# First loads split over two queues, and identity transposes at each change of part, in a hybrid GLA and Conformer block

## The chip, the cores and the metric

The kernel runs on the 8 cores of one Trainium2 chip. Each core computes its own 256 of the 2048 positions, and nothing is exchanged between cores. The metric is the device time, in microseconds, of the slowest core.

## The reference, cut to what matters

One layer: RMSNorm, one input projection, a gated linear attention (GLA) part and a Conformer convolution part side by side, an output projection, then a squared-ReLU MLP and a last RMSNorm.

```python
xn = rmsnorm(h, norm1_g[l])
proj = jnp.einsum('bsd,de->bse', xn, w_in[l])
k = proj[..., OFF_K:OFF_V]          # 256 columns
z = proj[..., OFF_A:OFF_C]          # 16 columns, the low-rank decay
...                                 # q, v, g, conv columns, GLA, convolution, w_out
hn = rmsnorm(h, norm2_g[l])
ff = jnp.square(jax.nn.relu(jnp.einsum('bsd,df->bsf', hn, w_mlp_in[l])))
h = h + jnp.einsum('bsf,fd->bsd', ff, w_mlp_out[l])
return rmsnorm(h, final_norm_g)
```

The change touches only the start: the product of a core's own 256 positions with the k and z columns (272 columns) of `w_in`.

## The kernel before, in words

All products are fp32 by splitting: an operand becomes a high part (`hi`, rounded) and a low part (`lo`, the rest), and `three_products` (lines 112 to 115) adds three matmuls. The order of the work on each engine is written out by hand, and the engines are tied together by semaphores.

**The first six loads.** SyncE (SP) loads the array `first` into `first_raw` in six parts (lines 469 to 471). The inner dimension of 1024 is cut into 8 blocks k of 128, and `PART_AT = (0, 1, 2, 4, 6, 7, 8)` says that the parts hold the blocks 0, 1, 2 to 3, 4 to 5, 6 and 7. For each block a part holds 272 columns of weights (`kz_raw`) and 288 columns of the core's transposed input with its halo (`xo_raw`). The parts are here called p0 to p5: p0 is 284 KB, p1, p4 and p5 are 280 KB each, p2 and p3 560 KB each. Each part has a semaphore of its own, `first_ld[i]`. Behind them in SP's program stand three weight units of 512 KB (`load_unit`, line 452: q 0, q 1 and the first "gate" unit), two loads of `own_nat` (line 475), one of `halo_nat`, and then `load_unit(3)` (the first "in" unit), which waits until the low part of unit q 0 is made (line 449), since it takes its buffer.

**Making the operands.** For each part VectorE (DVE) casts the weights to `own_kz_hi` (line 1203), GpSimd (POOL) makes `own_kz_lo` (line 584; DVE does it for the last part, line 1206), ScalarE (ACT) makes `xo_hi` for each block (line 775), and DVE makes `xo_lo` for each block (line 1210). ACT begins with a load of its function table (line 771). Behind these DVE makes the low parts of the weight units q 0, q 1 and "in" 0 (line 1032), and ACT their high parts (line 673).

**TensorE.** 16 transposes of the identity (`WARM_UPS`, line 1587) run ahead of all else. Then for each block k there are 6 matmuls (two tiles of 128 positions, three products each, line 1596), 48 in all, here called the kz product. Before a block TensorE waits for `own_kz_lo` of its part and `xo_lo` of the block (lines 1589 to 1593). Behind it stand q 0 (from line 1605), q 1, "gate" 0, "in" 0 and then the broadcast of the row scales (line 1618).

Of the kernel before, what the change touches and what calls it, by code (L numbers as in the profile page):

```python
# [46 lines left out]
KT = D_MODEL // P  # L47
# [32 lines left out]
PART_AT = (0, 1, 2, 4, 6, 7, 8)  # L80
PARTS = len(PART_AT) - 1
KX = KZ + XO
B_WARM, WARM_UPS = 1, 16
EXP_LN = "natural_log_exp_and_others"


# [1 line left out]
B_Q, B_RSTD, B_ZT, B_KT = 2, 3, 4, 5  # L88
# [23 lines left out]
def three_products(nc, out, w_hi, w_lo, x_hi, x_lo, first, last):  # L112
    nc.tensor.matmul(out, w_hi, x_hi, start=first, stop=False)  # L113
    nc.tensor.matmul(out, w_hi, x_lo, start=False, stop=False)  # L114
    return nc.tensor.matmul(out, w_lo, x_hi, start=False, stop=last)  # L115
# [25 lines left out]
def hybrid_block(nc, x_nat, x_tr, first, w_units, w_up_rows, columns, gain2, gain_f, out):  # L141
    with ExitStack() as ctx:
        place = {}

        def sb(name, shape, dt=F32):
            tile = ctx.enter_context(nc.sbuf_tensor(name, shape, dt))
            size = math.prod(shape[1:]) * (2 if dt == BF16 else 4)
            place[name] = nc.sbuf_base - -(-size // 32) * 32
            return tile

        def over(tile, name, shape, dt=F32, skip=0):
            return nc.alloc_sbuf_tensor_at(name, shape, dt, offset=place[tile] + skip)

        def sem(name):
            return ctx.enter_context(nc.semaphore(name))
# [21 lines left out]
        first_raw = over("xt_hi", "first_raw", [P, KT + KT * KX])  # L177
# [56 lines left out]
        ident = sb("ident", [P, P])  # L234
# [29 lines left out]
        acc = ctx.enter_context(nc.psum_tensor("acc", [P, 8, 512], F32))  # L264


        first_ld = [sem(f"first_ld{i}") for i in range(PARTS)]
# [145 lines left out]
        first_k = first_raw[:, KT:].rearrange("p (k c) -> p k c", c=KX)  # L413
        kz_raw, xo_raw = first_k[:, :, 0:KZ], first_k[:, :, KZ:KX]

        def part(i):

            return slice(PART_AT[i], PART_AT[i + 1])

        def part_of(k):  # L420

            return max(i for i in range(PARTS) if PART_AT[i] <= k)

        def cols(k, w=P):
            return slice(k * w, (k + 1) * w)

        def tile_of(n):

            return NP - 1 - n
# [14 lines left out]
        @block.sync  # L444
        def _(sp):
            def load_unit(u):

                if u >= RING:
                    sp.wait_ge(w_lo_ok[u % RING], u // RING)
                name, i = UNIT_NAMES[u]  # L450
                src = w_units[STORED_AT["v" if name == "v_again" else name, i]]
                sp.dma_start(w_raw[:, u % RING, :], src).then_inc(w_ld[u % RING], 16)

            def load_prefix(n):

                if n >= 2:
                    sp.wait_ge(xt_lo_ok, n - 1)
                else:
                    sp.wait_ge(own_sq, TT)
                sp.dma_start(xt_raw[:, n % 2, :], x_tr[tile_of(n)]).then_inc(xt_ld[n % 2], 16)  # L460
                if n >= XN_RAW:
                    sp.wait_ge(xn_lo_ok, n - XN_RAW + 1)
                elif n >= 2:
                    sp.wait_ge(ke_ok, TT)
                else:
                    sp.wait_ge(wk_lo_ok, KT)
                sp.dma_start(xn_raw[:, n % XN_RAW, :], x_nat[tile_of(n)]).then_inc(xn_ld[n % XN_RAW], 16)

            for i in range(PARTS):
                c = slice(KT + PART_AT[i] * KX if i > 0 else 0, KT + PART_AT[i + 1] * KX)  # L470
                sp.dma_start(first_raw[:, c], first[:, c]).then_inc(first_ld[i], 16)
            for u in range(RING):
                load_unit(u)
            for t in range(TT):
                sp.dma_start(own_nat[:, t, :], x_nat[NP + t]).then_inc(own_ld[t], 16)
            sp.dma_start(halo_nat[0:HALO, :], x_nat[NP - 1, P - HALO:P, :]).then_inc(own_ld[TT], 16)
            for u in range(RING, RING + 2):
                load_unit(u)
            sp.dma_start(w_up_raw[0:Z_ROWS, :], w_up_rows).then_inc(consts_ld, 16)
            sp.dma_start(const_cols[:, :], columns).then_inc(consts_ld, 16)  # L480
            first_g = UNIT_AT["g", 0]
            for u in range(RING + 2, first_g):
                load_unit(u)
            load_prefix(0)
            load_prefix(1)
            for u in range(first_g, first_g + RING):
                load_unit(u)
            for n in range(2, NP):
                load_prefix(n)
            for u in range(first_g + RING, first_g + 2 * RING):  # L490
                load_unit(u)

            sp.wait_ge(xt_lo_ok, NP)
            sp.wait_ge(tap_ok, NTAPS)
            for u in range(first_g + 2 * RING, UNIT_AT["out", OUT_ORDER[4]]):
                load_unit(u)
            sp.dma_start(g2_row[:, :], gain2.broadcast_to([P, D_MODEL])).then_inc(g2_ld, 16)
            for t in range(TT):
                sp.dma_start(h_sb[:, t, :], x_nat[NP + t]).then_inc(res_ld, 16)
            for u in range(UNIT_AT["out", OUT_ORDER[4]], UNIT_AT["up", 8]):  # L500
                load_unit(u)

            sp.wait_ge(ht_lo_ok, 2 * TT)
            sp.dma_start(gf_row[:, :], gain_f.broadcast_to([P, D_MODEL])).then_inc(gf_ld, 16)
            for u in range(UNIT_AT["up", 8], NU):
                load_unit(u)
            for t in range(TT):
                for b, ready in enumerate((fin_a, fin_v)):
                    sp.wait_ge(ready, t + 1)
                    sp.dma_start(out[t * P:(t + 1) * P, cols(b, 512)], hn[:, t, cols(b, 512)]).then_inc(out_st, 16)  # L510
            sp.wait_ge(out_st, 16 * 2 * TT)

        @block.gpsimd
        def _(pool):
# [66 lines left out]
            for i in range(PARTS - 1):  # L581
                pool.wait_ge(okz_hi, i + 1)
                c = part(i)
                nc.gpsimd.tensor_tensor(own_kz_lo[:, c, :], kz_raw[:, c, :], own_kz_hi[:, c, :].bitcast(F32),
                                        ALU.subtract).then_inc(okz_lo, 1)
# [80 lines left out]
        def _(act):  # L666
# [101 lines left out]
                nc.scalar.activation(kd_hi[:, n % 2, :], acc[:, B_K[n % 2], 0:KEY], ACT.Copy).then_inc(kd_hi_ok, 1)  # L768


            nc.scalar.preload_act_table_set(EXP_LN)

            for k in range(KT):
# [228 lines left out]
        def _(dve):  # L1002
# [197 lines left out]
            for i in range(PARTS):  # L1200
                c = part(i)
                dve.wait_ge(first_ld[i], 16)
                nc.vector.tensor_copy(own_kz_hi[:, c, :], kz_raw[:, c, :]).then_inc(okz_hi, 1)
                if i == PARTS - 1:
                    dve.wait_ge(okz_hi, PARTS)
                    nc.vector.tensor_tensor(own_kz_lo[:, c, :], kz_raw[:, c, :], own_kz_hi[:, c, :].bitcast(F32),
                                            ALU.subtract).then_inc(okz_last, 1)
                for k in range(PART_AT[i], PART_AT[i + 1]):
                    dve.wait_ge(xo_hi_ok, k + 1)
                    nc.vector.scalar_tensor_tensor(out=xo_lo[:, k, :], in0=xo_raw[:, k, :], scalar=g1_first[:, k:k + 1],  # L1210
                                                   in1=xo_hi[:, k, :].bitcast(F32), op0=ALU.mult,
                                                   op1=ALU.subtract).then_inc(xo_lo_ok, 1)
# [249 lines left out]
        def _(pe):  # L1462
# [123 lines left out]
            for n in range(WARM_UPS):  # L1586
                nc.tensor.transpose(acc[:, B_WARM + n // 4, cols(n % 4)], ident[:, :], ident[:, :])
            for k in range(KT):
                if part_of(k) < PARTS - 1:
                    pe.wait_ge(okz_lo, part_of(k) + 1)  # L1590
                else:
                    pe.wait_ge(okz_last, 1)
                pe.wait_ge(xo_lo_ok, k + 1)
                for t in range(TT):
                    c = slice(HALO + t * P, HALO + (t + 1) * P)
                    ins = three_products(nc, acc[:, B_KZ[t], 0:KZ], xo_hi[:, k, c], xo_lo[:, k, c],
                                         own_kz_hi[:, k, :], own_kz_lo[:, k, :], k == 0, k == KT - 1)
                    if k == KT - 1:
                        ins.then_inc(okz_pe, 1)
# [19 lines left out]
            for t in range(TT):  # L1619
                c = slice(HALO + t * P, HALO + (t + 1) * P)  # L1620
# [7 lines left out]
            for t in range(TT):  # L1628
                for a in range(PAIRS):
                    c = slice(a * OWN + t * P, a * OWN + (t + 1) * P)  # L1630
# [15 lines left out]
            for i in range(4):  # L1646
                hi, lo = weights("v", i)
                for t in range(TT):
                    c = slice(HALO + t * P, HALO + (t + 1) * P)
# [80 lines left out]
            for i in range(4):  # L1730
                hi, lo = weights("v_again", i)
                for k in range(2):
                    kk = 2 * i + k
                    pe.wait_ge(mt_lo_ok, kk + 1)
                    for a in range(PAIRS):
                        c = slice(k * 512 + a * 2 * DV, k * 512 + (a + 1) * 2 * DV)
# [211 lines left out]
```

## Time and profile before

| what | value |
|---|---|
| median of the runs before | 415.49 us (415.14 to 415.55, 3 runs) |
| time of the profiled execution | 415.0 us |
| span of its slowest core (core 2) | 413.3 us |
| spans of the 8 cores | 411.2 to 413.3 us |
| TensorE busy in the span | 395.0 us (96%) |
| VectorE, ScalarE, GpSimd busy | 271.5, 256.5, 176.3 us |

The span runs from the first to the last instruction of a core; the time of the execution is 1.7 us longer. Durations in the rows below come from this one execution. TensorE's ends are modelled, so starts are the safer figures. The granted clock (PEclk) is 1.00 for 2.4 GHz and 0.50 for 1.2 GHz; ahead of the first record of the clock, in the first 6 to 8 us, the column holds 1.00 whatever the speed was, and there the distance between matmuls tells it.

### The profile page before, as it was taken

What the parts mean: (1) busy time and instruction counts of PE and PEld (TensorE: products, weight loads), DVE (VectorE), ACT (ScalarE), POOL (GpSimd) and SP (SyncE); (2) the same over time, 40 slices, a digit from 0 to 9 for tenths busy, and PEclk for the clock granted to TensorE, in tenths of its full rate; (3) what the DMA queues carried; (4) which work ended last, traced back from release to release, by engine and by line L of the source; (5) the groups of instructions that cost most, each with busy time, mean ns of one, the idle gap of its engine ahead of it and who ended that gap; (6) DMA issues with size and microseconds to landing.
All of it is one profiled execution on the core that took longest, in us unless ns stands there. A gap on an engine that the chain in (4) does not pass through costs nothing.

```text
span 413.3 us, 7027 instructions; the slowest of 8 cores (411.2 to 413.3 us)
## 1 busy us (share of the span) xinstructions
PE 395.0 (96%) x2566; PEld 356.1 (86%) x2566; DVE 271.5 (66%) x529; ACT 256.5 (62%) x418; POOL 176.3 (43%) x146
## 2 busy tenths in 40 slices
PE   5899989799999999999999999999999999999993
PEld 5899978598889999988787999999999888888882
DVE  3827999878899989868466666776768322332324
ACT  3567887778988876389464667566566444433434
POOL 3595383377878888400002323322224233223324
PEclk9699999989999999999999999999999999999998
DMA  8973596244445521245933476646565566666522
GB/s 192 309 225 126 166 294 216 101 154 153 155 152 159 156 96 51 93 163 178 282 111 129 128 252 210 191 157 202 183 180 180 184 198 195 197 198 192 178 103 102
DMA packets 20188, 71.20 MB, mean 172 GB/s; under 512 B 2249, under 2 KB 2458, under 8 KB 20154
## 3 DMA queue, kind: packets, MB, share of 16 engines
q1 hardware_dynamic: 20154, 70.75, 54.1%
q8 instruction: 21, 0.34, 0.4%
q14 instruction: 13, 0.11, 0.1%
HBM read 69.69 MB, written 1.05 MB: 171 GB/s over the span
## 4 chain that ended last, share of the span: by engine, by line
PE 73%; DVE 12%; ACT 6%; DMA 3%; issue 3%; POOL 1%; SPq 0%; POOLq 0%; ACTq 0%; DVEq 0%
PE acc L113 22%; PE acc L115 22%; PE acc L114 22%; DVE w_lo L1032 2%; ACT w_hi L673 2%; DMA first_raw<-first 2%; DMA w_raw<-w_units 1%; DVE probs L1117 1%; PE acc L1832 1%; DVE qe L1082 1%; PE acc L1756 1%; PE acc L1755 1%; ACT xn_hi L718 1%; DVE ke L1102 1%; POOL w_lo L524 1%
## 5 line engine op out<-in xcount | busy, mean ns | idle before, releaser
L673 ACT ACTIVATE w_hi<-w_raw 128x1024 fp32r<-128x1024 f32 x94 | 99.0, 1058 | 84.7 <-PE acc L115 73.4
L1032 DVE TENSOR_TENSOR w_lo<-w_raw,w_hi 128x1024 fp32r<-128x1024 f32 x65 | 80.9, 1251 | 75.1 <-ACT w_hi L673 74.9
L524 POOL TENSOR_TENSOR w_lo<-w_raw,w_hi 128x1024 fp32r<-128x1024 f32 x29 | 71.8, 2476 | 132.7 <-ACT w_hi L673 132.7
L113 PE MATMUL acc<-hT_hi,w_hi 128*128 128x256 f32 x240 | 68.0, 283 | 0.0
L115 PE MATMUL acc<-hT_hi,w_lo 128*128 128x256 f32 x240 | 67.9, 283 | 0.0
L114 PE MATMUL acc<-hT_lo,w_hi 128*128 128x256 f32 x240 | 67.9, 283 | 0.0
L1020 DVE SCALAR_TENSOR_TENSOR acc<-u_sb,const_cols,acc 128x256 f32<-128x256 f32 x116 | 50.9, 481 | 0.0
L113 PE MATMUL acc<-w_hi,ff_hi 128*128 128x512 f32 x128 | 49.8, 389 | 0.0
L114 PE MATMUL acc<-w_lo,ff_hi 128*128 128x512 f32 x128 | 49.8, 389 | 0.0
L115 PE MATMUL acc<-w_hi,ff_lo 128*128 128x512 f32 x128 | 49.8, 389 | 0.0
L114 PEld LDWEIGHTS acc<-hT_lo,w_hi 128*128 128x128 f32 x240 | 46.1, 192 | 0.0
L115 PEld LDWEIGHTS acc<-hT_hi,w_lo 128*128 128x128 f32 x240 | 46.1, 192 | 0.0
L113 PEld LDWEIGHTS acc<-hT_hi,w_hi 128*128 128x128 f32 x240 | 46.1, 192 | 0.0
L551 POOL TENSOR_TENSOR xt_lo<-xt_raw,xt_hi 128x1024 fp32r<-128x1024 f32 x14 | 34.6, 2469 | 14.4 <-ACT xt_hi L710 14.4
L1416 DVE TENSOR_TENSOR ff_lo<-ff,ff_hi 128x256 fp32r<-128x256 f32 x32 | 28.5, 891 | 15.3 <-ACT ff_hi L966 15.3
L559 POOL TENSOR_TENSOR xn_lo<-xn_raw,xn_hi 128x1024 fp32r<-128x1024 f32 x14 | 33.7, 2407 | 9.5 <-ACT xn_hi L718 8.5
L113 PE MATMUL acc<-wk_hi,xt_hi 128*128 128x272 f32 x112 | 33.6, 300 | 1.0 <-POOL xt_lo L551 1.0
L115 PE MATMUL acc<-wk_hi,xt_lo 128*128 128x272 f32 x112 | 33.1, 296 | 0.0
L114 PE MATMUL acc<-wk_lo,xt_hi 128*128 128x272 f32 x112 | 33.0, 295 | 0.0
L113 PE MATMUL acc<-xo_hi,w_hi 128*128 128x288 f32 (+1 forms) x104 | 30.5, 293 | 0.0
L114 PE MATMUL acc<-xo_lo,w_hi 128*128 128x288 f32 (+1 forms) x104 | 30.2, 290 | 0.0
L115 PE MATMUL acc<-xo_hi,w_lo 128*128 128x288 f32 (+1 forms) x104 | 30.1, 290 | 0.0
(260 smaller groups left out, 895.8 us busy)
## 6 DMA issues: line engine op xcount, KB each, us to landing
w_raw<-w_units SPq DMA_DIRECT2D x94, 512.0 KB, 4.5
xt_raw<-x_tr SPq DMA_DIRECT2D x14, 512.0 KB, 3.7
xn_raw<-x_nat SPq DMA_DIRECT2D x14, 512.0 KB, 3.6
first_raw<-first SPq DMA_DIRECT2D x2, 560.0 KB, 8.0
own_nat<-x_nat SPq DMA_DIRECT2D x2, 512.0 KB, 14.2
h_sb<-x_nat SPq DMA_DIRECT2D x2, 512.0 KB, 10.3
out<-hn SPq DMA_DIRECT2D x4, 256.0 KB, 2.3
first_raw<-first SPq DMA_DIRECT2D x3, 280.0 KB, 9.0
```

The source lines that it names most:

```text
L113: nc.tensor.matmul(out, w_hi, x_hi, start=first, stop=False)
L114: nc.tensor.matmul(out, w_hi, x_lo, start=False, stop=False)
L115: return nc.tensor.matmul(out, w_lo, x_hi, start=False, stop=last)
L524: nc.gpsimd.tensor_tensor(w_lo[:, slot, :], w_raw[:, slot, :], w_hi[:, slot, :].bitcast(F32), ALU.subtract).then_inc(w_lo_ok[slot], 1)
L551: nc.gpsimd.tensor_tensor(xt_lo[:, i, :], xt_raw[:, i, :], xt_hi[:, i, :].bitcast(F32), ALU.subtract).then_inc(xt_lo_ok, 1)
L559: nc.gpsimd.tensor_tensor(xn_lo[:, i, :], xn_raw[:, n % XN_RAW, :], xn_hi[:, i, :].bitcast(F32), ALU.subtract).then_inc(xn_lo_ok, 1)
L673: nc.scalar.activation(w_hi[:, slot, :], w_raw[:, slot, :], ACT.Copy).then_inc(w_hi_ok, 1)
L718: nc.scalar.activation(xn_hi[:, n % 2, :], xn_raw[:, n % XN_RAW, :], ACT.Copy).then_inc(xn_hi_ok, 1)
L1020: nc.vector.scalar_tensor_tensor(out=dst, in0=src, scalar=cw_col[:, j, k:k + 1], in1=sums, op0=ALU.mult, op1=ALU.add).then_inc(tap_ok, 1)
L1032: nc.vector.tensor_tensor(w_lo[:, slot, :], w_raw[:, slot, :], w_hi[:, slot, :].bitcast(F32), ALU.subtract).then_inc(w_lo_ok[slot], 1)
L1082: ins = nc.vector.tensor_tensor(qe[:, lv, :, :].rearrange("p a (n s) -> p a n s", s=s), q4[:, :, :, 1, :], fac_half(1, lv, s), ALU.mult)
L1416: nc.vector.tensor_tensor(ff_lo[:, i, :], ff[:, i % 2, :], ff_hi[:, i, :].bitcast(F32), ALU.subtract).then_inc(ff_lo_ok, 1)
```

## The change

SP issues the loads of p0, p2 and p4 alone. ACT issues those of p1, p3 and p5 in its own queue, ahead of the load of its table. On TensorE, before the waits of the blocks 1, 2, 4 and 6 (those that begin a part, without block 0 and block 7), three transposes of the identity are put, 12 in all. They write the PSUM bank `B_ZT`, which is free then.

```diff
-B_WARM, WARM_UPS = 1, 16
+B_WARM, WARM_UPS, WARM_BETWEEN = 1, 16, 3
...
+        def load_part(queue, i):
+
+            c = slice(KT + PART_AT[i] * KX if i > 0 else 0, KT + PART_AT[i + 1] * KX)
+            queue.dma_start(first_raw[:, c], first[:, c]).then_inc(first_ld[i], 16)
+
...
-            for i in range(PARTS):
-                c = slice(KT + PART_AT[i] * KX if i > 0 else 0, KT + PART_AT[i + 1] * KX)
-                sp.dma_start(first_raw[:, c], first[:, c]).then_inc(first_ld[i], 16)
+            for i in range(0, PARTS, 2):
+                load_part(sp, i)
...
+            for i in range(1, PARTS, 2):
+                load_part(act, i)
             nc.scalar.preload_act_table_set(EXP_LN)
...
             for k in range(KT):
+                if 0 < k < KT - 1 and k in PART_AT:
+                    for n in range(WARM_BETWEEN):
+                        nc.tensor.transpose(acc[:, B_ZT, cols(n)], ident[:, :], ident[:, :])
                 if part_of(k) < PARTS - 1:
                     pe.wait_ge(okz_lo, part_of(k) + 1)
```

## Rows read from the trace of the kernel before

**Rows 1.** Spans and mean granted clock of three of the eight cores.
```profile
core 2: 413.3 us, clock 0.984
...
core 6: 411.2 us, clock 0.986
core 7: 412.5 us, clock 0.991
```

**Rows 2.** Timeline of TensorE, VectorE and ScalarE, core 2: start, duration, idle before.
```profile
2.11 3.68 PE L1587 MATMUL acc<-ident 128*128 128x128 f32 x16 [2.11 <-POOL head_cols L576]
...
5.47 0.56 PE L113 MATMUL acc<-own_kz_hi,xo_hi 128*128 128x272 f32 x1
...
6.97 0.44 PE L113 MATMUL acc<-own_kz_hi,xo_hi 128*128 128x272 f32 x1
...
7.40 0.29 PE L115 MATMUL acc<-own_kz_hi,xo_lo 128*128 128x272 f32 x1
...
7.78 0.29 PE L115 MATMUL acc<-own_kz_hi,xo_lo 128*128 128x272 f32 x1
9.21 0.96 ACT L775 ACTIVATE xo_hi<-first_raw 128x288 fp32r<-128x288 f32 x2 [3.56 <-DMA first_raw<-first]
...
9.78 2.03 DVE L1210 SCALAR_TENSOR_TENSOR xo_lo<-first_raw,xo_hi 128x288 fp32r<-128x288 f32 x2
10.68 1.49 ACT L775 ACTIVATE xo_hi<-first_raw 128x288 fp32r<-128x288 f32 x3 [0.51 <-DMA first_raw<-first]
...
11.53 0.57 PE L113 MATMUL acc<-own_kz_hi,xo_hi 128*128 128x272 f32 x1 [3.46 <-DVE xo_lo L1210]
...
15.94 0.51 DVE L1210 SCALAR_TENSOR_TENSOR xo_lo<-first_raw,xo_hi 128x288 fp32r<-128x288 f32 x1
...
18.82 0.28 PE L1605 MATMUL acc<-xo_hi,w_hi 128*128 128x256 f32 x1
```

**Rows 3.** Windows of core 2: busy us by engine, clock, DMA share, GB/s.
```profile
1.00:2.00 1.00, 0.00 (x0) 0.00 (x0) 0.00 (x0) 1.00 (x1) 0.76 (x10) 1.00 0.34 43
2.00:3.00 1.00, 0.89 (x4) 0.89 (x5) 0.00 (x0) 0.07 (x1) 0.78 (x6) 1.00 0.81 236
...
11.00:12.00 1.00, 0.47 (x2) 0.51 (x3) 1.00 (x3) 1.00 (x3) 0.07 (x1) 0.50 0.94 281
...
17.00:18.00 1.00, 1.00 (x8) 1.00 (x7) 1.00 (x2) 0.22 (x2) 0.00 (x0) 0.71 1.05 344
```

**Rows 4.** Line 1618 on cores 2, 6, 7: ns min, median, max; first and last start (us).
```profile
L1618 PE MATMUL acc<-diag,ones x2: 271/282/292, 31.0 to 31.1; 32*128 32x32 f32 x2
L1618 PE MATMUL acc<-diag,ones x2: 271/282/292, 29.5 to 29.6; 32*128 32x32 f32 x2
L1618 PE MATMUL acc<-diag,ones x2: 271/282/292, 30.4 to 30.6; 32*128 32x32 f32 x2
```

**Rows 5.** Core 7: line 1605, and TensorE's wait for weights (total, times, longest).
```profile
L1605 PE MATMUL acc<-xo_hi,w_hi x8: 277/282/282, 17.0 to 18.6; 128*128 128x256 f32 x8
...
PE acc L113 <- DVE w_lo L1032: 1.0, 1, 1.0
```

**Rows 6.** Timeline of core 2: the issue of the loads, and ScalarE's start.
```profile
0.79 1.28 ACT L771 ACT_TABLE_LOAD   x1 [0.79 <-PEq L1941]
...
0.79 2.87 SPq L471 DMA_DIRECT2D first_raw<-first  x6
...
3.86 0.54 ACT L775 ACTIVATE xo_hi<-first_raw 128x288 fp32r<-128x288 f32 x1 [1.79 <-DMA first_raw<-first]
...
5.12 0.54 ACT L775 ACTIVATE xo_hi<-first_raw 128x288 fp32r<-128x288 f32 x1 [0.72 <-DMA first_raw<-first]
```

**Rows 7.** Timeline of ScalarE, core 4: the work on p2 and on p3.
```profile
9.24 0.96 ACT L775 ACTIVATE xo_hi<-first_raw 128x288 fp32r<-128x288 f32 x2 [1.97 <-DMA first_raw<-first]
11.17 0.96 ACT L775 ACTIVATE xo_hi<-first_raw 128x288 fp32r<-128x288 f32 x2 [0.97 <-DMA first_raw<-first]
```

**Rows 8.** Chain that ended last, core 2: two transposes at full clock (start, us).
```profile
32.04 0.23 PE acc L1625 x2
```

## The prediction

> **What bounds the kernel now.** I read the cores first: core 2, the slowest, spans 413.3 us, core 6 411.2 and core 7 412.5 [rows 1]. The profiled execution took 415.0 us, 1.7 us beyond core 2's span and 0.49 us below the median of the runs, 415.49. Then I read the timeline of the first 20 us, the only stretch that the change touches. The reader is to see one hole on TensorE: its last matmul of block 1 starts at 7.78, and the next one starts at 11.53, after 3.46 us of idleness that VectorE's `xo_lo` ended [rows 2]. Behind that stands a transfer: ScalarE waited 3.56 us and VectorE began at the same moment, 9.21, when p2 had landed [rows 2].
>
> From there VectorE sets the pace. It works without a break from 9.21 to 16.45 (the start of its last `xo_lo`, 15.94, plus 0.51), which is 7.24 us of casts and low parts for p2 to p5 [rows 2]. p3 begins on ScalarE at 10.68, well before VectorE is through with p2 at 11.81 (9.78 plus 2.03) [rows 2]. So a later landing of p2 moves the end of this stretch by as much, while p3 has slack.
>
> The second thing to see is the clock. The matmuls of block 1 had sped up: three of them take from 7.40 to 7.78, 0.127 us each, against 1.50 us for the six from 5.47 to 6.97, 0.25 each [rows 2]. After the hole the granted clock is 0.50 (1.2 GHz) from 11 on and comes back to 2.4 GHz only between 17 and 18 [rows 3]. TensorE then needs 7.29 us, from 11.53 to 18.82, for the last 36 matmuls [rows 2]. On core 7 the next product begins at 17.0 instead [rows 5], so on core 2 the low clock, not the data, sets the end of the kz product.
>
> Does this start matter to the end? Core 6 reaches line 1618 at 29.5, core 2 at 31.0 [rows 4], and their spans differ by 2.1 us [rows 1]. A lead or lag of 1.5 us at 30 us is still there at the end, so I carry what happens up to line 1618 to the end one to one. Core 7 limits what can be won: it had the kz product done at 17.0, but then waited 1.0 us for a low part of weights [rows 5] and reached line 1618 at 30.4 [rows 4].
>
> **The loads.** Six loads leave SP in 2.87 us, 0.48 each [rows 6]. Three of them now leave ScalarE, 3 x 0.48 = 1.44 us, ahead of the table load of 1.28 us. ScalarE began at 0.79, so it is ready at 0.79 + 1.44 + 1.28 = 3.51, and its first work came at 3.86, when p0 had landed [rows 6]. I take zero for it; with 0.85 us for an issue instead of 0.48, it would be 1.1 us later than now and p0's work 0.8 us late, still inside the wait for p2. SP issues its weight units 1.44 us sooner, and they stand behind p4 in its queue, so they gain nothing while the transfers fill the engines.
>
> They do fill them: the DMA engines are busy 0.81 of 2 to 3 us and 0.94 of 11 to 12 [rows 3]. What two queues can add is the unused start, 0.66 us in the second from 1 to 2 and 0.19 in the next, at most 0.85 us of transfer time [rows 3]. What they take away is the order. Now p2 has 564 KB ahead of it and is through when 1124 KB are; if the two queues take turns, p2 and p3 run side by side, both through when 1684 KB are, p3's place today. That place is 1.47 us after p2's on core 2 (9.21 to 10.68) [rows 2] and 1.93 us on core 4 (9.24 to 11.17) [rows 7]. If instead SP's queue were served first, p2 would skip p1's 280 KB, and p1's work follows p0's by 5.12 - 3.86 = 1.26 us [rows 6]. So p2 moves by something between -1.26 - 0.85 = -2.1 us and +1.93 us. No row shows a second queue. I take turns as the nearest to a set of engines that is busy throughout, 1.47 us later, less 0.66 us of the empty second: **+0.8 us** for p2, and as much for VectorE's chain behind it.
>
> The Trainium skill ("DMA: Bandwidth & Descriptors", "Issuing engines are not separate DMA queues") speaks against this half of the change: loads started by different engines run on the same 16 DMA engines and interleave, and all that is saved is the time to issue them. By that rule alone p2 would be 1.47 us late and the sum 0.7 us larger.
>
> **The transposes.** 16 of them take 2.11 to 5.47 at the start, 0.21 us each at 1.2 GHz [rows 2]; two later ones at full clock take 0.23, 0.115 each [rows 8]. The six at blocks 1 and 2 fall before the wait for p2 and are hidden by it: 6 x 0.21 = 1.3 us lies in a hole of 3.46; without that cover they would cost 0.7 to 1.3. The six at blocks 4 and 6 are not hidden on core 2, where TensorE runs without a wait from 11.53 to 18.82. At the low clock they cost 6 x 0.21 = 1.26. If the low clock lasts as long after the restart as now, the work that they displace runs at full clock behind it, and they cost 6 x 0.115 = **0.7 us**. I take that, with 0 (a core that waits for data anyway) and 1.26 as ends. That they shorten the low clock is possible and is a rival below: three of them fill 0.35 us of a hole of over 3.
>
> **The sum.** TensorE restarts 0.8 us later, at 12.3, and ends the kz product at 18.82 + 0.8 + 0.7 = 20.3 on the slowest core. q 0, q 1, "gate" and "in" follow as now, 12.2 us to line 1618 (18.82 to 31.0), which becomes 32.5. Weights are not late: VectorE makes the low part of "in" 0.8 us later, and core 7's limit of 30.4 becomes about 31.2. Span 413.3 + 1.5 = 414.8, 416.5 against the profiled 415.0; against the median **417.0 us**.
>
> **Rivals.** (1) *p2 comes earlier and the hole closes.* If the two queues move more at the start, or p2 passes p1, p2 lands before 8 us, and TensorE waits some 1.5 us less. Then the clock holds as on core 7, the kz product ends at 17.0 or sooner, and the transposes fall into short waits. The limit is then the weights: line 1618 at 30.4 as on core 7 or 29.5 as on core 6 [rows 4], 0.6 to 1.5 us gained, 414.9 to 414.0, middle 414.4. It decides at p2's landing: below about 8.5 us this wins. For it: 0.85 us of engines unused at the start. Against it: the engines are full after that.
>
> (2) *Nothing measurable.* p2 is 0.8 us late, but the transposes hold the clock. TensorE then follows the data, 17.8 instead of 17.0, earlier than core 2's 18.82 by 1.0, and the weights put line 1618 at about 31.2: some 415.5. For it: the matmuls sped up on core 2 after only 1.7 us of matmuls (5.47 to about 7.2) that followed 16 transposes, while after the restart the low clock lasted some 6 us [rows 2, 3]; so transposes seem to count for the clock. Against it: 0.35 us of work in a hole of 3. The Trainium skill ("TensorE: Matmul & The Clock Gate", "Part 4: PE-mode transpose") says that the full clock does not engage for transposes; by that this rival would fall and its chance go to the forecast.
>
> (3) *The upper ends.* p2 1.93 us late and the six transposes 1.26: +3.2 us, 418.7.
>
> **How the numbers follow.** The forecast has 0.44, rival 1 0.32, rival 2 0.17, rival 3 0.07. About 0.2% (0.83 us) is what a measurement of this kernel can tell from no change: below 414.66 is faster, above 416.32 slower. The forecast and rival 3 are slower but for 0.02; rival 1 is faster but for 0.03; rival 2 is the same. That gives 0.29, 0.22, 0.49. The forecast's own range is 416.2 to 417.8 (p2 by 0.3 to 1.3, transposes 0.4 to 1.0). The range goes from 414.0, the best of rival 1, to 418.2, halfway towards rival 3.
>
> **What would show it.** Right: ScalarE's work on p2 starts at about 10.0 and within 0.5 us of p3's being there; the hole ahead of block 2 stays above 3 us; the clock is 0.50 behind it; line 1605 starts after 19.5 on the slowest core and line 1618 after 32. Wrong: p2's work starts before 9, the first `xo_lo` of p2 ends before 11, or the clock stays at 1.00 through the hole.

## The result and the profile after

The changed kernel takes 418.25 us (median of 4 runs, 417.95 to 418.47) against 415.37 for the kernel before in the same comparison: ratio 1.0063, 95% interval 1.0049 to 1.0078. It is slower, by 2.9 us of the medians where the prediction had 1.5. All eight spans are longer than the longest before (413.3), and the slowest core is another one. The view of the cores, after:

```profile
core 1: 413.7 us, clock 0.988
core 2: 415.5 us, clock 0.984
...
core 5: 416.2 us, clock 0.988
```

The timeline of core 5, the slowest, after (start, duration, engine, line, operation, idle before it and what ended that; as in [rows 2] and [rows 6]):

```profile
0.79 1.37 ACTq L419 DMA_DIRECT2D first_raw<-first  x3
...
2.19 1.28 ACT L777 ACT_TABLE_LOAD   x1 [2.19 <-issue]
...
7.80 0.96 ACT L781 ACTIVATE xo_hi<-first_raw 128x288 fp32r<-128x288 f32 x2 [4.32 <-DMA first_raw<-first]
...
9.40 0.57 PE L113 MATMUL acc<-own_kz_hi,xo_hi 128*128 128x272 f32 x1 [3.62 <-DVE xo_lo L1216]
...
11.92 2.67 ACT L781 ACTIVATE xo_hi<-first_raw 128x288 fp32r<-128x288 f32 x6 [3.16 <-DMA first_raw<-first]
...
14.24 0.36 PE L113 MATMUL acc<-own_kz_hi,xo_hi 128*128 128x272 f32 x1 [0.50 <-DVE xo_lo L1216]
...
15.82 0.49 PE L1597 MATMUL acc<-ident 128*128 128x128 f32 x3
...
16.59 0.39 PE L113 MATMUL acc<-own_kz_hi,xo_hi 128*128 128x272 f32 x1 [0.28 <-POOL own_kz_lo L588]
...
18.67 0.51 DVE L1216 SCALAR_TENSOR_TENSOR xo_lo<-first_raw,xo_hi 128x288 fp32r<-128x288 f32 x1
...
19.10 4.57 DVE L1038 TENSOR_TENSOR w_lo<-w_raw,w_hi 128x1024 fp32r<-128x1024 f32 x2
...
19.31 3.28 POOL L528 TENSOR_TENSOR w_lo<-w_raw,w_hi 128x1024 fp32r<-128x1024 f32 x1 [0.22 <-ACT w_hi L677]
...
20.15 0.28 PE L1614 MATMUL acc<-xo_hi,w_hi 128*128 128x256 f32 x1
```

Four things are to be seen. **The issue is free:** ScalarE is ready at 3.47 (2.19 plus 1.28) and its first data come at 7.80. **The loads land late and in lumps:** p0 and p1 are both there at 7.80, and p2 to p5 are all there by the time ScalarE reaches them, from 11.92 on without a break (`x6`). **VectorE works without a break behind p2**, as before: from 11.92 to 19.18 (18.67 plus 0.51) it takes 7.26 us, where [rows 2] give 7.24. q 0 starts 0.97 us later, at 20.15. **The hole has moved:** 3.62 us of idleness now stand ahead of block 0 and only 0.50 ahead of block 2. The matmuls of blocks 0 and 1 are 0.225 us apart (1.2 GHz). From 14.24 on they follow at 2.4 GHz with waits of 0.50 and 0.28; behind p2 the low clock doesn't bound this core. Cores 0, 1 and 7 are like it, with q 0 0.96 to 0.98 us behind VectorE's last operand; on 2, 3, 4 and 6 it comes 1.8 to 1.9 us behind, since matmuls behind the hole run at 1.2 GHz there.

Its neighbour core 4 got its first loads at 4.47, and p2 2.4 us sooner than core 5 (timeline of ScalarE, after):

```profile
4.47 0.96 ACT L781 ACTIVATE xo_hi<-first_raw 128x288 fp32r<-128x288 f32 x2 [0.99 <-DMA first_raw<-first]
9.55 1.81 ACT L781 ACTIVATE xo_hi<-first_raw 128x288 fp32r<-128x288 f32 x4 [4.12 <-DMA first_raw<-first]
```

This holds in every pair of neighbours, (0, 1), (2, 3), (4, 5), (6, 7): work on p0 starts at 4.5 to 5.1 on cores 1, 2, 4 and 6 and at 6.9 to 8.5 on 0, 3, 5 and 7; work on p2 at 9.6 to 10.3 and 11.4 to 12.2 (before: 8.7 to 9.2 on all eight). The windows of cores 4 and 5, after, show it in the last column, GB/s (the columns are those of [rows 3]):

```profile
3.00:4.00 1.00, 1.00 (x7) 1.00 (x6) 0.00 (x0) 0.48 (x1) 0.00 (x0) 1.00 1.10 403
...
3.00:4.00 1.00, 1.00 (x7) 1.00 (x6) 0.00 (x0) 0.47 (x1) 0.00 (x0) 1.00 1.04 235
```

In the same microsecond before, the two cores moved 277 and 283 GB/s. The engines of both are busy throughout (1.10 and 1.04 after); the bytes are not shared evenly. The other pairs are alike after: 262 and 356 GB/s on cores 0 and 1, 347 and 232 on 2 and 3, 360 and 208 on 6 and 7.

The broadcast of the row scales, line 1618 before and 1627 now, answers to [rows 4]; core 5, then core 2, after:

```profile
L1627 PE MATMUL acc<-diag,ones x2: 271/282/292, 33.2 to 33.3; 32*128 32x32 f32 x2
L1627 PE MATMUL acc<-diag,ones x2: 271/282/292, 31.4 to 31.5; 32*128 32x32 f32 x2
```

The slowest core is 2.2 us later here than the slowest before (31.0), but its span is 2.9 us longer. Core 2 is 0.4 us later here and its span 2.2 us longer. So something is lost a second time behind this line. Windows of core 2 over the start of the loop over the earlier positions, before and then after (clock is the third figure from the end):

```profile
82.00:84.00 2.00, 2.00 (x13) 2.00 (x12) 1.84 (x6) 1.97 (x6) 2.00 (x2) 0.61 0.48 160
84.00:86.00 2.00, 2.00 (x11) 2.00 (x10) 0.81 (x2) 0.90 (x1) 1.56 (x2) 0.54 0.76 213
86.00:88.00 2.00, 2.00 (x13) 1.70 (x12) 1.37 (x6) 0.38 (x1) 1.37 (x1) 1.00 0.37 152
```

```profile
82.00:84.00 2.00, 1.26 (x5) 1.26 (x6) 1.96 (x6) 1.94 (x5) 1.98 (x2) 0.50 0.13 16
84.00:86.00 2.00, 2.00 (x11) 2.00 (x10) 1.84 (x5) 2.00 (x4) 1.79 (x3) 0.50 0.67 246
86.00:88.00 2.00, 2.00 (x11) 2.00 (x10) 0.05 (x1) 0.15 (x1) 1.77 (x1) 0.50 0.83 252
```

Near 77 to 82 us TensorE waits in both kernels for the tiles `la_lo` (1.5 us) and `z3T` (0.4) and for `xt_lo`, the low part of the third tile of earlier positions (0.8 to 1.0), and then the granted clock falls to 0.50 (1.2 GHz). On core 2 this low stretch is over by 86 us before and not by 88 after. From the broadcast to the first matmul of the up projection a core takes 193.5 to 194.0 us with the shorter stretch and 194.3 to 195.9 with the longer one. Before, one core of eight had the longer one; after, six of eight, core 5 among them (194.8). Cores 2 and 6, with 195.7 and 195.9, also have a wait for ScalarE's `v_sb` on the way; the waits of core 2 from 32 to 75 us, after (total, times, longest):

```profile
PE acc L113 <- ACT v_sb L853: 0.8, 1, 0.8
```

### The profile page after: what moved, and what is told of

It reads as the page before. It is cut to its first block, busy times and chain, and to the rows that moved or that the text cites. A ratio compares the mean times of both kernels' runs of the same rounds, so it can differ in the third digit from the quotient of the medians.

```text
span 416.2 us, 7051 instructions; the slowest of 8 cores (413.7 to 416.2 us)
## 1 busy us (share of the span) xinstructions
PE 396.7 (95%) x2578; PEld 356.7 (86%) x2578; DVE 274.1 (66%) x529; ACT 256.2 (62%) x418; POOL 177.6 (43%) x146
## 4 chain that ended last, share of the span: by engine, by line
PE 71%; DVE 16%; ACT 5%; issue 3%; DMA 3%; POOL 1%; POOLq 0%; SPq 0%; ACTq 0%; DVEq 0%
PE acc L113 22%; PE acc L115 22%; PE acc L114 22%; DVE w_lo L1038 4%; DMA first_raw<-first 3%; DVE fac L1074 1%; ACT w_hi L677 1%; DVE xo_lo L1216 1%; DVE probs L1123 1%; PE acc L1841 1%; DVE qe L1088 1%; PE acc L1765 1%; PE acc L1764 1%; ACT xn_hi L722 1%; DVE wk_lo L1253 1%
## 5 line engine op out<-in xcount | busy, mean ns | idle before, releaser
L1038 DVE TENSOR_TENSOR w_lo<-w_raw,w_hi 128x1024 fp32r<-128x1024 f32 x65 | 84.0, 1298 | 68.9 <-ACT w_hi L677 68.7
L528 POOL TENSOR_TENSOR w_lo<-w_raw,w_hi 128x1024 fp32r<-128x1024 f32 x29 | 72.9, 2515 | 130.1 <-ACT w_hi L677 130.1
L115 PE MATMUL acc<-xo_hi,w_lo 128*128 128x288 f32 (+1 forms) x104 | 30.1, 289 | 0.0
```

The lines of the kernel that those rows point to most:

```text
L528: nc.gpsimd.tensor_tensor(w_lo[:, slot, :], w_raw[:, slot, :], w_hi[:, slot, :].bitcast(F32), ALU.subtract).then_inc(w_lo_ok[slot], 1)
L1038: nc.vector.tensor_tensor(w_lo[:, slot, :], w_raw[:, slot, :], w_hi[:, slot, :].bitcast(F32), ALU.subtract).then_inc(w_lo_ok[slot], 1)
```

## The experiments

Each ratio is to the kernel before on the same chip in the same batch. Its median was 415.52 us for the first four runs, 418.74 for the next four and 414.89 for the last three, so only ratios are compared across batches.

**One part alone: the queues.** The changed kernel without the twelve transposes.

```diff
-                if 0 < k < KT - 1 and k in PART_AT:
-                    for n in range(WARM_BETWEEN):
-                        nc.tensor.transpose(acc[:, B_ZT, cols(n)], ident[:, :], ident[:, :])
```

> The changed kernel without its 12 transposes: the two queues alone. Theory (the two queues take turns, so p2 lands with p3, and VectorE's chain of 7.24 us begins later): ScalarE's work on p2 starts at 9.5 to 12.2 us on the eight cores, with p3's blocks right behind it without a wait, as in the changed kernel, and the time is 417.5 to 418.5, within 0.5 us of the changed kernel's 418.25. Rival (the transposes carry the loss): 416 or less. Beside it: in each pair of neighbouring cores one has p0 and p1 before 5.5 us and the other only at 7 to 8.5 us, also without the transposes, if it comes from the two queues.

Ratio 1.0051 (1.0034 to 1.0067): nearly the whole loss. The uneven pairs are there as well, without a transpose: ScalarE's work on p0 starts at 4.75 us on core 1 and at 6.21 on core 0, that on p2 at 9.72 and 10.79. (The profiled run, 415.97 us, was the lowest of its eight.)

**The other part alone: the transposes.** The kernel before with the twelve transposes and one queue.

```diff
+                if 0 < k < KT - 1 and k in PART_AT:
+                    for n in range(WARM_BETWEEN):
+                        nc.tensor.transpose(acc[:, B_ZT, cols(n)], ident[:, :], ident[:, :])
```

> The kernel before with the 12 transposes and all six loads in SP's queue. Theory (the queues carry the loss): p2's work starts at 8.7 to 9.3 us as before, time 415.2 to 416.0. By the prediction's own price of the six transposes on a core at the low clock (0.7, at most 1.26): 416.1 to 416.6. Rival (they hold the clock through the hole ahead of block 2): granted clock 1.00 from 10 to 17 us on all cores, time 414.4 to 415.0.

Ratio 1.0005 (0.9992 to 1.0018): nothing that can be measured, in either direction. The windows of core 2 show why a gain at the start would not arrive:

```profile
11.00:12.00 1.00, 1.00 (x10) 1.00 (x9) 0.87 (x2) 0.80 (x3) 0.84 (x1) 1.00 0.90 306
82.00:84.00 2.00, 2.00 (x11) 2.00 (x10) 1.84 (x6) 2.00 (x5) 1.92 (x3) 0.50 0.83 254
84.00:86.00 2.00, 2.00 (x11) 2.00 (x10) 0.50 (x2) 0.60 (x1) 1.63 (x2) 0.50 0.68 209
```

Here the clock was 1.00 behind the hole (0.50 before, [rows 3]), and the core reached the broadcast at 29.1 instead of 31.0. But on the way TensorE then waited for what it had not waited for before, or less (waits of core 2 from 32 to 75 us),

```profile
PE acc L113 <- ACT v_sb L847: 0.9, 1, 0.9
...
PE acc L113 <- DVE w_lo L1032: 0.4, 1, 0.4
```

and the low stretch near 80 us was the longer one, so that at the up projection the core was later than before (225.7 against 225.0). In this profile seven of eight cores had the longer stretch. The clock was 1.00 from 12 to 13 us on cores 0, 2, 5 and 6 and 0.50 on 1, 3, 4 and 7; before it was 1.00 on 1 and 7 and 0.96 on 3. Three transposes don't settle which.

**The second queue used later.** Two queues, no transposes; ScalarE issues p1, p3 and p5 behind its work on p0, at 4 to 5 us.

```diff
-            for i in range(1, PARTS, 2):
-                load_part(act, i)
             nc.scalar.preload_act_table_set(EXP_LN)
...
+                if k == 0:
+                    for i in range(1, PARTS, 2):
+                        load_part(act, i)
```

> Two queues without transposes, but ScalarE issues p1, p3 and p5 only behind its work on p0, at about 4.5 us. Theory (turns): p0 alone lands at 3.8 to 4.5 on all cores, p2 runs ahead of p1 and p3 and lands by 9.2 or sooner; p1, needed first by TensorE, lands at 7 to 9; time 415 to 417, at least 1 us below the changed kernel. Rival (a second queue is slow by itself, or ScalarE's issuing costs): 418 or more, and p0 late on every other core.

A miss: ratio 1.0151 (1.0126 to 1.0177). p0 did land evenly, at 3.8 to 5.0 us on all cores. But p1, issued at 4.70 on core 5, was there only at 13.89 (timeline of ScalarE):

```profile
4.69 0.54 ACT L779 ACTIVATE xo_hi<-first_raw 128x288 fp32r<-128x288 f32 x1 [2.62 <-DMA first_raw<-first]
4.70 1.87 ACTq L419 DMA_DIRECT2D first_raw<-first  x3
13.89 1.39 ACT L779 ACTIVATE xo_hi<-first_raw 128x288 fp32r<-128x288 f32 x3 [8.67 <-DMA first_raw<-first]
```

The DMA view of core 5 from 8 to 12 us and then from 12 to 16 (packets, MB, share; q1 is SP's queue, q10 ScalarE's):

```profile
q1 hardware_dynamic: 276, 0.97, 79.2%
q10 hardware_dynamic: 102, 0.23, 23.1%
...
q10 hardware_dynamic: 186, 0.64, 49.0%
q1 hardware_dynamic: 188, 0.68, 48.1%
```

From 4 to 8 us ScalarE's queue moved nothing; from 8 to 12 it got a fifth of the bytes, and only from 12 on as many as SP's. So two queues that are both full get about the same bytes here, but the one that started while the other was deep got there late (p1's blocks start at 12.9 to 13.9 us on all eight cores). Why it starts so slowly stays open.

**Finer parts.** The kernel before with p2 cut into two loads.

```diff
-PART_AT = (0, 1, 2, 4, 6, 7, 8)
+PART_AT = (0, 1, 2, 3, 4, 6, 7, 8)
```

> The kernel before with p2 cut in two (parts at blocks 0, 1, 2, 3, 4, 6, 7, 8; seven loads in SP's queue): block 2 no longer waits for block 3's bytes. If VectorE's chain behind p2's landing sets the end of the kz product: the first work on block 2 starts some 1 us sooner (8.0 to 8.6 instead of 8.7 to 9.2), the product ends 0.6 to 1 us sooner, time 414.5 to 415.0. If the low clock or the weights behind set it: 415.2 to 415.6.

Ratio 1.0005 (0.9990 to 1.0021): no difference, although ScalarE's work on block 2 starts 0.8 to 2 us earlier (6.9 on core 0, 8.5 on core 4). So in the kernel before an earlier p2 gains nothing; by the expectation, the low clock or the weights behind set the time there.

**p1 alone in the second queue.** The kernel before; ScalarE issues p1, SP the other five. This tells the order of the loads from a second queue as such.

```diff
+                if i != 1:
...
+                    sp.dma_start(first_raw[:, c], first[:, c]).then_inc(first_ld[i], 16)
...
+            act.dma_start(first_raw[:, c1], first[:, c1]).then_inc(first_ld[1], 16)
             nc.scalar.preload_act_table_set(EXP_LN)
```

> One edit to the kernel before: ScalarE issues p1 in its own queue, SP keeps p0, p2, p3, p4 and p5; no transposes. Theory (the two queues share the engines by turns, and what costs is only that p3 then shares with p2): here p1 has the same bytes ahead of p2 as before, p0 + p1 + p2 = 1124 KB are through at the same time, p2's work starts at 8.7 to 9.3 as before on every core, and the time is that of before within 0.8 us (415 to 416.3). Rival (a second queue at the start costs in itself, by the uneven split between neighbouring cores): p0 and p1 land at 6 to 8 us on one core of each pair, p2's work there starts after 10, and the time is 416.5 to 418.

Ratio 0.9992 (0.9979 to 1.0004): the theory's side. Timeline of ScalarE, core 0 and then core 2:

```profile
6.59 0.96 ACT L778 ACTIVATE xo_hi<-first_raw 128x288 fp32r<-128x288 f32 x2 [4.08 <-DMA first_raw<-first]
8.77 0.96 ACT L778 ACTIVATE xo_hi<-first_raw 128x288 fp32r<-128x288 f32 x2 [1.23 <-DMA first_raw<-first]
...
4.87 0.96 ACT L778 ACTIVATE xo_hi<-first_raw 128x288 fp32r<-128x288 f32 x2 [2.36 <-DMA first_raw<-first]
7.86 0.96 ACT L778 ACTIVATE xo_hi<-first_raw 128x288 fp32r<-128x288 f32 x2 [2.03 <-DMA first_raw<-first]
```

The pairs are uneven for p0 and p1 again (6.59 and 4.87). But p2, with the same 1124 KB ahead of and in it as before, starts at 7.7 to 9.0 on all cores, and nothing is lost. So a second queue, and the uneven landing of p0 and p1, cost nothing by themselves here. What is left of the change is that p3 shares the engines with p2 (p5 was moved back too, but stands behind p3).

**Holding the clock in the hole.** The kernel before, one queue, with 24 transposes ahead of block 2.

```diff
+                if k == 2:
+                    for n in range(24):
+                        nc.tensor.transpose(acc[:, B_ZT, cols(n % 4)], ident[:, :], ident[:, :])
```

> One edit to the kernel before: 24 transposes of the identity stand on TensorE ahead of its block 2, one queue for the loads. Theory (the low clock behind the hole of 3.5 us is a cost on the cores where it drops, and three transposes are too few to keep it): 24 take 2.8 us of the hole at 0.115 each, the granted clock stays 1.00 from block 1 to q 0 on nearly all cores, q 0 starts at 16.5 to 17.5 everywhere instead of 17.0 to 18.8; then the weights limit, line 1612 and its like come at 29.0 to 30.0, and the time is up to 1 us lower (414.4 to 415.5). Rival (transposes don't count for the clock): it drops all the same, the 24 take 5 us at 0.21 and overrun the hole by 1.5 us, and the time is 416.5 to 417.5.

Ratio 0.9977 (0.9964 to 0.9991), faster. Timeline of TensorE, core 2:

```profile
8.58 2.78 PE L1591 MATMUL acc<-ident 128*128 128x128 f32 x24
11.12 0.37 PE L113 MATMUL acc<-own_kz_hi,xo_hi 128*128 128x272 f32 x1
11.32 0.29 PE L114 MATMUL acc<-own_kz_lo,xo_hi 128*128 128x272 f32 x1
11.45 0.28 PE L115 MATMUL acc<-own_kz_hi,xo_lo 128*128 128x272 f32 x1
```

The 24 take 2.78 us, 0.116 each, and block 2 follows with no wait, its matmuls 0.13 apart: 2.4 GHz. They take 2.78 us on all eight cores, the granted clock is 1.00 from there to q 0, and q 0 starts at 16.5 to 17.0 (before 17.0 to 18.8). The rule of the Trainium skill that the prediction cited ("TensorE: Matmul & The Clock Gate", "Part 4: PE-mode transpose") is that the full clock does not engage for transposes; here a clock that had risen was kept by them, and the measurement decides. It even rose with nothing else ahead: on core 4 of the changed kernel the 16 at the start were all that TensorE had run, and its first matmuls, from 6.08 us on, were 0.127 apart from the second one on.

**Holding the clock near 80 us.** The kernel before with 12 transposes in the wait for `la_lo`, behind two other waits that free their bank, and 8 ahead of the third tile's keys. `hold(n)` issues n transposes of the identity.

```diff
+                if n == 2:
+                    hold(8)
                 if n < NP:
                     prefix_k(n)
...
+                if n == 1:
+                    pe.wait_ge(probs_ok, TT * SELECTS)
+                    pe.wait_ge(upd_ok, 1)
+                    hold(12)
```

> One edit to the kernel before: 12 transposes of the identity on TensorE in the wait of 1.5 us for la_lo of the first tile (near 77 us) and 8 in the wait of 1.0 us ahead of the third tile's keys (near 80 us); nothing at the start is changed. Theory (the clock falls to 0.50 for 3.4 or 6.8 us behind these waits, and what a core gains or loses at 30 us is blurred by which of the two it gets): the granted clock stays 1.00 through 76 to 90 us on all cores, the way from line 1618 to the line of the up projection, 193.8 us with the shorter low stretch, becomes 192.2 to 193 on all cores, and the time is 414 to 415. Rival (transposes don't hold the clock there, or the loop is paced by VectorE and ScalarE and not by TensorE): 193.8 or more stays and the time is 415 to 416.5.

Ratio 0.9947 (0.9931 to 0.9963), more than expected. Windows of core 2:

```profile
82.00:84.00 2.00, 2.00 (x16) 2.00 (x17) 2.00 (x6) 1.94 (x5) 2.00 (x1) 1.00 0.59 158
84.00:86.00 2.00, 2.00 (x16) 1.87 (x15) 1.84 (x8) 1.35 (x4) 1.58 (x4) 1.00 0.48 158
```

The clock is 1.00 from 76 to 90 us on all eight cores; the rows count 32 matmuls in these four microseconds, where those above count 24 in the kernel before and 16 in the changed one. From the broadcast to the up projection it takes 193.2 to 194.0 us. That is not the 192.2 to 193 expected; this chip granted only 0.81 for some stretches (30 to 35 us on core 0, for one), which may be why. The run with p1 alone, on the same chip, took 194.6 to 196.5.

**Both holds, one queue.**

> Both edits of the two runs before it (24 transposes ahead of block 2, 12 and 8 near 77 and 80 us), one queue. Theory: the gains add, 413.3 to 414.8. Rival: neither holds the clock, 416 to 418.

Ratio 0.9932 (0.9913 to 0.9952): the gains add (0.23% and 0.53% make 0.76%, measured 0.68%). This version beats both kernels.

**Both holds with the two queues.** The changed kernel, 24 transposes instead of three ahead of block 2 (the three ahead of blocks 1, 4 and 6 stay), and the 12 and 8.

> The changed kernel with its two queues, but 24 transposes instead of three ahead of block 2, and the 12 and 8 near 77 and 80 us. Theory (the loss of the changed kernel is p2's late landing and VectorE's chain behind it, no matter what the clock does): a good part of the loss stays although the clock is held near 80 us; ratio to before 0.997 to 1.000, that is 0.4 to 0.7% above the one-queue kernel with the same two holds (0.993). Rival (the loss was the low clock): ratio 0.991 to 0.995, as with one queue.

Ratio 1.0019 (1.0004 to 1.0035), above both ranges: 0.7 to 0.9% more than one queue with the holds (0.9932; 0.9948 in the same batch, there with the finer parts of the next run). It does not decide between the two, for on the late cores the 24 transposes stood in no wait. Timeline of TensorE and VectorE, core 1:

```profile
13.55 3.17 PE L1597 MATMUL acc<-ident 128*128 128x128 f32 x24
...
17.99 0.51 DVE L1216 SCALAR_TENSOR_TENSOR xo_lo<-first_raw,xo_hi 128x288 fp32r<-128x288 f32 x1
...
21.74 0.28 PE L1614 MATMUL acc<-xo_hi,w_hi 128*128 128x256 f32 x1
```

TensorE's wait stood ahead of block 0 here (4.27 us), blocks 0 and 1 ran at 1.2 GHz, and the 24 transposes held up block 2, whose operands were made by 13.1. From block 1 to the broadcast the trace shows no wait of TensorE. q 0 starts 3.2 us behind VectorE's last operand (2.2 to 2.6 on cores 3, 4 and 7), against 0.9 to 1.1 on the early cores. So 1.2 to 2.2 us of the lag of the late cores came from TensorE's own work behind the late p0, and not from p2. An estimate from these rows: with 1.0 us, core 1 would start q 0 at 19.5 and reach the broadcast 12.2 us later, at 31.7, still behind the 28.5 to 30.1 of one queue with the holds in this batch. The view of the cores:

```profile
core 0: 410.3 us, clock 0.996
core 1: 414.4 us, clock 0.995
core 2: 410.6 us, clock 0.998
core 3: 412.9 us, clock 0.991
```

One core of each pair got its loads at 4.5 to 4.7 us (0, 2, 5 and 6) and spans 410.2 to 410.7; the other one at 6.6 to 8.5, and spans 412.9 to 414.4. With the clock held near 80 us what is late at the broadcast stays late, whatever made it late: line 1627 on core 0 and on core 1,

```profile
L1627 PE MATMUL acc<-diag,ones x2: 271/282/292, 29.5 to 29.6; 32*128 32x32 f32 x2
L1627 PE MATMUL acc<-diag,ones x2: 271/282/292, 33.9 to 34.0; 32*128 32x32 f32 x2
```

is 4.4 us apart, and the spans 4.1. On all cores the way from there to the up projection is 192.3 to 193.1 us, against 193.9 to 195.2 in the changed kernel as it is, in the same batch.

**Both holds and finer parts, one queue.**

> One queue, both holds (24; 12 and 8), and p2 cut in two, so that block 2 can begin earlier. Theory (with the clock held, what limits line 1618 and its like is the weights behind the loads, so an earlier block 2 gains nothing): ratio 0.992 to 0.995, the same as without the cut (0.993). Rival (with the clock held the kz product follows the loads): 0.990 to 0.992.

Ratio 0.9948 (0.9931 to 0.9965): the theory's side, no gain from the cut. The way from the broadcast to the up projection is 192.3 to 193.0 us here as well.

**The changed kernel again**, in the last batch.

> The changed kernel unaltered, to stand beside the others in the same batch. Both theories: ratio 1.004 to 1.008 as in the comparison of the two kernels (1.006).

Ratio 1.0076 (1.0047 to 1.0106), as before. Again one core of a pair is late (p0 at 5.08 and 6.55 on cores 0 and 1, 6.35 and 4.76 on 2 and 3), but not the same ones. The core that is last at the broadcast, at 33.0, is core 3, which got p0 early. TensorE there:

```profile
12.85 0.57 PE L113 MATMUL acc<-own_kz_hi,xo_hi 128*128 128x272 f32 x1 [3.95 <-DVE xo_lo L1216]
```

Its p2 came at 10.54; behind the hole of 3.95 us the matmuls are 0.226 apart (1.2 GHz) up to 18.8 us, and q 0 starts at 20.87. On the next three at the broadcast, cores 4, 1 and 6 (32.0 to 32.4), block 2 also restarts at 1.2 GHz.

## Why the prediction was right in direction and short in size

**p2 lands with p3, and VectorE's chain follows.** Right, and it is the cause: p1 alone in the second queue costs nothing (0.9992), the two queues without transposes cost 1.0051, and p2 and p3 are there together on all eight cores, with VectorE's last operand at 16.8 to 19.4 us instead of 15.9 to 16.5. How much of the loss would stay with the clock held everywhere, the run with both holds doesn't tell. The rule of the Trainium skill that the prediction cited ("DMA: Bandwidth & Descriptors", "Issuing engines are not separate DMA queues") is that loads of different engines interleave on the same DMA engines and only the time to issue is saved. The trace agrees as far as nothing was won by it; on half the cores p2 lost more than the 1.47 us that the prediction took for this.

**The size of p2's delay.** Wrong, and this is the step that failed: "1.47 us later, less 0.66 us of the empty second: +0.8 us". Both terms were off, and it had one delay for all cores. The 0.66 us of unused start did not come: from 1 to 2 us the DMA engines were busy 0.21 of the time on the mean of the eight cores, 0.24 before. p3's place was 1.8 us behind p2's on the mean before, and 1.47 was core 2's alone. So p2's work comes 2.0 us later on the mean (8.97 before, 10.96 after; p3's stood at 10.79). On top of it comes the uneven split: 0.3 to 1.6 us later on the cores that were served first and 2.2 to 3.3 on their neighbours (core 5: 8.89 to 11.92, 3.0 us), beyond the upper bound of 1.93. The metric is the slowest core. Not all of this reached q 0: on core 5 VectorE's last operand moved by 3.0 us (16.14 to 19.18), q 0 by 1.9 (18.3 to 20.15), since the low clock had set it before.

**The transposes.** The term of 0.7 us does not show in the time: 1.0005 (0.9992 to 1.0018) alone. On a core at the low clock they do take it: 0.49 and 0.25 us ahead of blocks 4 and 6 on core 3 of the second profile (15.71 to 16.20 and 19.05 to 19.30). On core 5 what those ahead of blocks 1, 2 and 4 take is covered by the waits of 0.50 and 0.28 us that follow. Only the last three, at 18.20, can have held up what follows, and by little: 18.67 plus 0.51 is when block 7's data come, and block 7 starts at 19.33, 0.15 us later.

**The path on the slowest core.** The forecast put the start of q 0 at 20.3, and it came at 20.15, but on core 5 in another way: not by a restart at 12.3 and the low clock, but by VectorE's chain at full clock. The forecast's own path is seen in the second profile of the changed kernel, on core 3: restart at 12.85, low clock, q 0 at 20.87. Both occur. On core 5 the signs named for it were met in part. p3 was there with p2; the hole ahead of block 2 was 0.50 us and not above 3, and the clock behind it was 1.00 and not 0.50. From q 0 to the broadcast came 13.05 us instead of 12.2, with a wait of 0.58 for a low part of weights: the two `w_lo` of VectorE took 4.57 us beside GpSimd's, 2.35 before.

**Carried one to one.** Only in part. The longer low stretch near 80 us costs a core about 1 us more than the shorter one (194.8 on core 5 against 193.6 and 193.7 on cores 0 and 7, after), and a core can meet a wait for `v_sb` on the way; the two took back what core 2 had won in the run with the transposes alone. With the clock held there, a lag at 30 us is carried to the end (4.4 against 4.1 us). So the 2.9 us of the span are 2.2 up to the broadcast and 0.8 from there to the up projection, where core 5 has the longer stretch, less 0.1 behind it.

**The rivals.** p2 did not come earlier anywhere (rival 1). Rival 2's full clock behind p2 is there on core 5, though it had been low for blocks 0 and 1, but the data were the limit by then: q 0 at 20.15, 2.3 us later than rival 2 had it. Rival 3's 418.7 was nearest in time, but not for its reasons: its p2 of 1.93 was exceeded, its 1.26 for the transposes does not show. The time, 418.25, lies 0.05 us beyond the range's upper end; the ratio of 1.0063 on the 415.49 that the forecast started from gives 418.1, just inside.

**What stays open:** why the bytes are shared unevenly between neighbours when each core starts two queues at once, and what decides which of the two is late; what decides whether the low stretch near 80 us is the shorter or the longer one; and how much of the loss the late p2 would cost with the clock full throughout.

## What to carry to other kernels

Where loads fill the DMA engines, a second queue changes only their order: count the bytes that now share the engines with the part that the critical engine waits for, and judge by the worst core. Look for the clock's fall behind waits of one to a few microseconds on TensorE, not only in the stretch that is changed; what is gained ahead of one can be lost in the next. Filling such a wait nearly completely with transposes of the identity was worth 0.2% and 0.5% here, while three of them in a hole of 3.5 us were worth nothing. Such a fill must stand where the wait is on every core: with the two queues the wait had moved on half of them, and the 24 held up block 2 there.

## What the hardware showed that was not expected

- Two queues started at once on every core split the bytes of the first microseconds unevenly between cores 0 and 1, 2 and 3, 4 and 5, 6 and 7: 403 against 235 GB/s on cores 4 and 5 from 3 to 4 us, 277 and 283 with one queue. Which core of a pair is late changed between two runs.
- A queue first used at 4.7 us, with the other one deep, moved nothing until 8 us and a fifth of the bytes from 8 to 12 (core 5).
- 24 transposes in a row kept the granted clock at 1.00 through a hole of 3 us on all eight cores, and 12 and 8 did so near 80 us. Behind 16 alone, at the start, the first matmuls of core 4 ran at full clock.
- Two `w_lo` on VectorE took 2.35 us with GpSimd idle and 4.57 while GpSimd made one too, which itself took 3.28 instead of 2.40.
